# The log-gate sums move ahead of the key gather on GpSimd, and two key sums and the last key turn move later on TensorE

## What was changed

On GpSimd the wait for the gates, the seven adds and the product of the sample's own query and key move from behind the memset of inv_n to ahead of the wait and the gather of the keys; the step "self" moves with them in the order of names. SyncE's first load of the dense ring waits for "n_zero", now GpSimd's last step of these. On TensorE the key sums of head 2 follow the tile ("gz", 0) and those of head 3 the tile ("gz", 2), each one own tile later. The turn of the last key head comes behind joined_and_below(5) and turn_maxima, and VectorE reads the maxima ahead of those keys.

```diff
-KEY_SUMS_AFTER = {("gq", 1): (0,), } | {("gv", h): (h,) for h in range(2, GH)}
+KEY_SUMS_AFTER = {("gq", 1): (0,), ("gz", 0): (2,), ("gz", 2): (3,)}
...
-POOL_STEPS = ("less_row0", "less_row1", "less_row2", "less_row3", "inverse_zero", "q_dec", "past", "n_zero", "self")
+POOL_STEPS = ("less_row0", "less_row1", "less_row2", "less_row3", "inverse_zero", "q_dec", "self", "past", "n_zero")
...
@@ SyncE, ROW_PE and ROW_DVE take the same order: max_turn ahead of turn_k3, max ahead of keys3
                 if u == LAST_RING:
-                    row_need(row_pool, "self")
+                    row_need(row_pool, "n_zero")
...
@@ GpSimd
             pool.tensor_tensor(q_dec[:], q_gdn[:, :, 0:OWNP], e_row, ALU.mult).then_inc(row_pool.sem, 1)
+            pool.wait_ge(S["logf_in"], 16)
+            for a in range(1, PER_LANE):
+                pool.tensor_tensor(logf[:, a], logf[:, a], logf[:, a - 1], ALU.add)
+                pool.drain()
+            pool.tensor_tensor(qk_self[:], q_fox[:, :, OWNC - 1], k_fox[:, :, SEQ], ALU.mult).then_inc(row_pool.sem, 1)
             pool.wait_ge(x_loaded, 16 * NB)
             gather("cache_k", past, "k_in")
...
             pool.memset(inv_n[0:BASE, :, :, BASE:2 * BASE], 0.0).then_inc(row_pool.sem, 1)
-            pool.tensor_tensor(qk_self[:], q_fox[:, :, OWNC - 1], k_fox[:, :, SEQ], ALU.mult)
-            pool.wait_ge(S["logf_in"], 16)
-            for a in range(1, PER_LANE):
-                pool.tensor_tensor(logf[:, a], logf[:, a], logf[:, a - 1], ALU.add)
-                pool.drain()
-            pool.drain().then_inc(row_pool.sem, 1)
...
@@ TensorE
-            done(turn_chunks(4, k_gdn[3]))
             joined_and_below(5)
             turn_maxima()
+            done(turn_chunks(4, k_gdn[3]))
             joined_and_below(6)
...
@@ VectorE
             fox_result(3)
+            all_maxima()
             scaled_keys(3, 4)
-            all_maxima()
             below_maxima()
```

More of the change, by code:

```diff
@@ L200 @@
 DVE_STEPS = ("exponent", "a")
-POOL_STEPS = ("less_row0", "less_row1", "less_row2", "less_row3", "inverse_zero", "q_dec", "past", "n_zero", "self")
-ROW_PE = ("q_all", "halo_s", "halo_turn", "self_s", "turn_k0a", "turn_k0b", "turn_k1", "turn_k2", "turn_k3", "max_turn", "max_all", "sum_all", "values", "dec_sk", "dec_turn",
+POOL_STEPS = ("less_row0", "less_row1", "less_row2", "less_row3", "inverse_zero", "q_dec", "self", "past", "n_zero")
+ROW_PE = ("q_all", "halo_s", "halo_turn", "self_s", "turn_k0a", "turn_k0b", "turn_k1", "turn_k2", "max_turn", "turn_k3", "max_all", "sum_all", "values", "dec_sk", "dec_turn",
           "dec_pv", "outer", "dec_o", "o_sum0", "o_sum1")
 ROW_ACT = ("q_all", "halo_exp", "halo_pt", "halo_cols", "exp", "rows", "o_sq", "o_std0", "o_std1")
-ROW_DVE = ("halo_max", "halo_inv", "self_s", "keys0a", "keys0b", "scored", "keys1", "keys2", "biased", "keys3", "max", "below", "sums", "inverse", "masked", "delta", "dec_mix",
+ROW_DVE = ("halo_max", "halo_inv", "self_s", "keys0a", "keys0b", "scored", "keys1", "keys2", "biased", "max", "keys3", "below", "sums", "inverse", "masked", "delta", "dec_mix",
            "state", "dec_o", "weighed")
```

## The computation

```python
proj = rms_norm(x, norm_mix) @ w_in        # FoX q|k|v|f, GDN q|k|v|a|b|z
# FoX: softmax attention, 8 heads of 64; for a sample also over 1024 cached rows
k_all = concat([past_k, fk]); v_all = concat([past_v, fv])
cum = cumsum(concat([past_lf, log_sigmoid(ff + b_forget)]))
s = q @ k_all.T * scale + (cum_q - cum_k); fox = softmax(mask(s)) @ v_all
# GDN: 4 heads of 128, gated delta rule
q, k = l2_normalize(silu(conv(q))), l2_normalize(silu(conv(k)))
S_t = exp(g_t) * S + beta_t * k_t (v_t - exp(g_t) * S.T @ k_t)^T;  o = S_t.T @ q_t
x = x + concat([fox, rms_norm(o) * silu(z)]) @ w_out
x = x + (silu(conv(h2 @ W_gate)) * (h2 @ W_up)) @ w_down
```

## The kernel as it stood

| | before |
|---|---|
| time, median of 3 runs | 504.93 us (503.8 to 505.76) |
| the profiled execution's own time | 506.99 us |
| its span, slowest core | 505.2 us (cores 502.0 to 505.2) |
| TensorE busy | 480.0 us (95%) |
| VectorE, ScalarE, GpSimd busy | 257.2, 193.1, 119.7 us |
| TensorE's share of the chain that ended last | 70% |

### Its profile

How to read it: one execution, slowest core, us unless ns; L and a number is a source line. 1 busy time by engine, 2 the same in 40 slices (tenths; PEclk the granted TensorE clock), 3 DMA queues, 4 the chain that set the end, 5 groups by cost and what they waited for, 6 DMA issues and landing times.

```text
span 505.2 us, 9682 instructions; the slowest of 8 cores (502.0 to 505.2 us)
## 1 busy us (share of the span) xinstructions
PE 480.0 (95%) x3919; PEld 459.0 (91%) x3919; DVE 257.2 (51%) x627; ACT 193.1 (38%) x346; POOL 119.7 (24%) x162
## 2 busy tenths in 40 slices
PE   6899999999999999999998699899999999999995
PEld 6899998989989999999985488788989999999995
DVE  2865989648766323214123447466456656562002
ACT  4595794656595243002116416424141000002101
POOL 1232302143253211178866070000000000000000
PEclk8799999999999999999999989999999999999999
DMA  8961223022320242310029400429689999997601
GB/s 214 293 199 43 85 83 76 9 84 84 84 70 15 83 114 96 65 61 1 1 70 116 134 1 4 167 92 302 199 293 312 299 290 289 293 292 264 251 4 42
DMA packets 28908, 69.18 MB, mean 137 GB/s; under 512 B 11208, under 2 KB 13520, under 8 KB 28480
## 3 DMA queue, kind: packets, MB, share of 16 engines
q1 hardware_dynamic: 28112, 64.05, 42.5%
q0 software_dynamic: 320, 4.23, 2.7%
q10 hardware_dynamic: 432, 0.28, 0.2%
HBM read 65.84 MB, written 2.72 MB: 136 GB/s over the span
## 4 chain that ended last, share of the span: by engine, by line
PE 70%; POOLq 8%; issue 7%; ACT 5%; DVE 4%; POOL 2%; DMA 2%; DVEq 1%; ACTq 1%; SPq 0%
PE ps L1141 16%; PE ps L189 8%; PE ps L190 8%; PE ps L191 8%; PE ps L1162 8%; POOLq L568 4%; POOLq L571 3%; PE ps L672 3%; PE ps L1074 2%; PE ps L1093 2%; DMA k_fox<-in_x 2%; PE ps L892 2%; PE ps L1108 2%; PE ps L734 1%; PE ps L1086 1%
## 5 line engine op out<-in xcount | busy, mean ns | idle before, releaser
L189 PE MATMUL ps<-x_hi,w_hi 128*128 128x342 f32 x384 | 125.6, 327 | 1.4 <-DVE ext L1480 1.1
L190 PE MATMUL ps<-x_lo,w_hi 128*128 128x342 f32 x384 | 122.8, 320 | 0.0
L191 PE MATMUL ps<-x_hi,w_lo 128*128 128x342 f32 x384 | 122.6, 319 | 0.0
L1141 PE MATMUL ps<-h_ffn,dense_ring 128*128 128x131 f32 (+1 forms) x704 | 79.4, 275 | 0.0
L1141 PEld LDWEIGHTS ps<-h_ffn,dense_ring 128*128 128x128 f32 x704 | 79.2, 191 | 0.0
L189 PEld LDWEIGHTS ps<-x_hi,w_hi 128*128 128x128 f32 x384 | 72.5, 189 | 2.2 <-DVE ext L1480 1.3
L190 PEld LDWEIGHTS ps<-x_lo,w_hi 128*128 128x128 f32 x384 | 72.6, 189 | 0.4
L191 PEld LDWEIGHTS ps<-x_hi,w_lo 128*128 128x128 f32 x384 | 72.5, 189 | 0.0
L549 POOL TENSOR_TENSOR w_lo<-ring,w_hi 128x1024 fp32r<-128x1024 f32 x15 | 37.3, 2488 | 130.7 <-ACT w_hi L1173 130.7
L1518 DVE SCALAR_TENSOR_TENSOR kv_gdn<-ext,gconv,kv_gdn 128x1028 f32<-128x1028 f32 x24 | 41.9, 1748 | 5.8 <-ACT kv_gdn L1173 4.6
L1162 PE MATMUL ps<-f_act,dense_ring 128*128 128x129 f32 x352 | 40.0, 274 | 0.0
(11 more groups left out here) (316 smaller groups left out, 780.7 us busy)
## 6 DMA issues: line engine op xcount, KB each, us to landing
dense_ring<-in_units SPq DMA_DIRECT2D x70, 512.0 KB, 5.4
ring<-in_units SPq DMA_DIRECT2D x32, 512.0 KB, 5.8
v_fox<-in_x SPq DMA_DIRECT2D x2, 684.0 KB, 13.2
owned<-in_x SPq DMA_DIRECT2D x1, 1368.0 KB, 20.5
k_fox<-in_x SPq DMA_DIRECT2D x2, 342.0 KB, 5.9
k_fox<-in_x SPq DMA_DIRECT2D x1, 684.0 KB, 9.2
consts<-in_consts SPq DMA_DIRECT2D x1, 540.5 KB, 15.4
v_fox<-in_x_own SPq DMA_DIRECT2D x1, 536.0 KB, 18.6
```

The source lines that it names most:

```text
L189: pe.matmul(out, w_hi, a_hi, start=first, stop=False)
L190: pe.matmul(out, w_hi, a_lo, start=False, stop=False)
L191: return pe.matmul(out, w_lo, a_hi, start=False, stop=last)
L1141: mm = pe.matmul(ps[:, 2 * (f % 2) + y, 0:cols.stop - cols.start], slot(u)[:, k], h_ffn[:, k, cols], start=k == 0, stop=k == KC - 1)
```

## Timing with the edit

Faster: a run takes 1.1% less time than it did.

| | before | after |
|---|---|---|
| time, median | 504.93 us (503.8 to 505.76) | 498.63 us (498.36 to 500.48) |
| ratio | | 0.9893, 95% interval 0.9875 to 0.9911 |
| the profiled execution's own time | 506.99 us | 498.63 us |
| its span by core | 502.0 to 505.2 us | 493.6 to 496.8 us |
| mean granted TensorE clock by core | 0.974 to 0.984 | 0.985 to 0.993 |

The medians are 6.3 us apart, the ratio says 5.4 us (504.93 x 0.0107); the ratio is an estimate of its own, and here and in the experiments it is not exactly the quotient of the medians. Of the 21 executions of before in the experiments' first group two, of 548 and 565 us, had one half of the chip at a lower clock and are left out of the ratios. The profiled execution of before was 2.1 us above its median, so the two traces differ by 8.4 us and show each step somewhat too large. The slowest core was core 2 before and core 6 after.

The account below looks back on a forecast made before the run. The prediction took TensorE, busy 95% of the span, to bound the kernel: 504.9 - 4.9 - 2.3 = 497.7 us, with about 0.7 us returning as short waits, so 498.4 us, range 496.3 to 501.8 us.

Parts of the forecast that it names:

- The main mechanism: TensorE's wait for GpSimd's step "self" ahead of the self scores goes once the gate adds precede the key gather: all 4.9 us.
- The step that failed: Between GpSimd's first and second gate add: its instruction stream waits behind the key gather's packets, a hole of 10.07 us.
- the strongest way to slower: GpSimd's 10 us hole falls inside the moved adds, key gather goes out 10 us later, about 508 us; slower 0.02.
- The key sums: On TensorE, a 2.0 us own tile fills each wait of 1.1 to 1.2 us ahead of the key sums: gives 2.3 us.
- waits that would turn up again on ScalarE or VectorE: Some of the gain returns as short waits on ScalarE or VectorE, about 0.7 us.
- The order of the last turn and the maxima: The changed order of the last key turn and the maxima was put at 0 to 0.5 us either way.

## Looking back

### Why the prediction was right, and where it was not

The time was forecast at 498.4 us and measured at 498.63 us, and the direction is right. The main mechanism held: TensorE's wait for GpSimd's gate sums went away. One explanation is wrong, two terms have other sizes and one is missing; that the sum came within 0.3 us is luck, as the errors cancelled.

**The main cause: a wait of 1.2 to 4.9 us on TensorE for GpSimd's gate sums.** The prediction took the wait off the end whole. That is right. With the gate adds moved alone the kernel took 500.38 us against 504.58 us, ratio 0.9927, and the wait was 0 on all cores. The adds had stood behind the gather of the cached keys; ahead of it they ran in 2.25 us, and placing the gather behind them did no harm: on the slowest core it went out at 272.20 us, landed at 283.4 us, and GpSimd's products on its data began at 287.48 us, when VectorE released them.

**The step that failed: why GpSimd had stood still.** The prediction read the 10.07 us of idle time between the first and the second add as GpSimd's instruction stream waiting behind the gather's packets. It was the drain with which the kernel orders each add behind the one before: on GpSimd it did not finish before the indirect gather issued ahead of it had landed. With the adds left behind the gather, but each waiting on a semaphore in place of a drain, all seven ran in 1.88 us while the gather was under way, and the kernel took 500.02 us (ratio 0.9922), as much as with the adds moved. With one drain put right behind the gather in the changed kernel, GpSimd stood still for 9.88 us, until 283.64 us, with the landing at 283.47 us. The prediction had the evidence and took only half of it: that the idle time ended with the landing was seen, that the next instruction in the code was a drain was not weighed. The Trainium skill says in "Runtime: NRT & Kernel Launch", section "Instruction fetch mechanics", that an engine fetches its next block of instructions by DMA while it runs the current one; by that rule a gather need not hold an engine up. The trace without the drains agrees: on core 0 the adds were done at 276.2 us and the gather landed at 282.5 us.

The wrong explanation also made the strongest way to slower, that the idle time would fall inside the moved adds, delay the gather by 10 us and make the kernel take 508 us. It could not: the idle time goes with a drain behind a gather under way, and the moved adds had only the small gather of the gates ahead of them, for which they wait anyway.

**The wait was taken at the size of one core.** 4.9 us is the wait of core 2, the slowest before. The others waited 3.2, 1.4, 2.9, 3.2, 2.8, 1.2 and 3.3 us; the median of the eight is 3.0 us.

**A term was missing: the clock behind the wait.** After the wait TensorE's granted clock was 0.50 from 289 to 293 us and 0.58 to 296 us on core 2, and with the wait gone it was 1.00 there on all cores. The self scores, the sample's eight small products that had waited, took 1.85 us before and 0.96 us after, and the first product with the values 3.52 and 1.96 us. From the start of the self scores to the start of the first product with the values the median over the cores fell from 2.8 to 1.7 us, and from there to the start of the chain over the eight chunks from 33.9 to 32.3 us: 2.7 us that no term of the sum had. It more than made up for what the wait was over-sized (4.9 - 3.0 = 1.9 us). The Trainium skill's "TensorE: Matmul & The Clock Gate", Part 1, says that the clock is halved or full by how busy TensorE has been lately; the trace agrees, with a granted clock of 1.00 from 280 to 284 us, where TensorE was busy throughout, and of 0.50 behind the idle time.

**The key sums gave 1.3 us and not 2.3 us.** TensorE had waited 1.1 to 1.2 us ahead of the L2 sums of each of two key heads. The prediction let a tile over the core's own tokens, 2.0 us, fill each of these waits. The first is gone. The second is not: by the code the sums of head 3 wait until ScalarE has read the turned values of head 1 out of the same banks. ScalarE ended that at 142.67 us before (core 2) and 142.52 us after (core 6), and the sums began 0.1 us later, at 142.78 and 142.62 us. So 0.7 us were left, as TensorE also came earlier by what the first wait gave; and 0.2 to 0.3 us turned up at a turn of values. 2.3 - 0.7 - 0.3 = 1.3 us. The prediction had set aside 0.7 us for waits that would turn up again on ScalarE or VectorE; the waits in this paragraph and the 0.2 us of the next come to 1.2 us. Alone, the sums did not move the time (504.65 us against 504.58 us), and the wait for GpSimd with half clock behind it still stood after them, at up to 2.8 us; how their 1.3 us were lost is not settled. With the gates moved they seem to pay: the gates and the sums together gave a ratio of 0.9872 on one chip, the gates alone 0.9927 on another; as the whole change gave 0.9893 and 0.9851 on two occasions, that difference does not give their size.

**The order of the last turn and the maxima**, put at 0 to 0.5 us either way, was not told apart from nothing: 0.2 us more of waiting on TensorE, a stretch from the first product with the values to the chain of 32.34 us with it and 32.29 us without it, and 497.95 us with it against 499.4 us without it, with intervals of the ratios that overlap (0.9828 to 0.9875 and 0.9854 to 0.989).

**The sum, by the two traces:** 3.0 us of waiting, 2.7 us of clock and 1.3 us of sums are 7.0 us of the medians over the cores, where the prediction had 4.9 + 2.3 - 0.7 = 6.5 us. 1.1 us more came behind the start of the chain (171.4 to 170.3 us to the last product), where five cores had one more stretch of half clock before and three after. That part varies from execution to execution: in the first execution of the changed kernel it fell on cores 1, 3 and 6, in the repeated one on cores 0, 2, 5 and 6, with a median of 171.0 us. The traces differ by 8.4 us and the timed medians by 6.3 us, so not all of this is in every execution, and the time is that of the slowest of eight cores.

### What to carry to other kernels

In this kernel a drain on GpSimd behind an indirect DMA was a wait for that DMA, in two places: put small arithmetic that others need ahead of the gather, or order it by semaphores, which here gave the same 0.8% without moving anything. Where an engine idles with "issue" as its releaser, compare the end of the idle time with the landings of its own transfers on all cores, and look at what instruction stands next in the code, drains too. Look for half clock behind a wait on TensorE and count it with the wait, and take its size over all cores, not from the slowest.

### What the runs showed of the hardware that was not expected

- The instruction behind a GpSimd drain began 0.13 to 0.21 us after the landing of the indirect gather ahead of it, on all eight cores, before with the drain between the adds and in the changed kernel with a drain right behind the gather (a gather of 2 MB, 9.5 to 14.6 us). The small gather of the gates behaved alike: on core 0 before, it landed at 265.05 us and the memset behind the next drain ran at 265.18 us. Arithmetic without a drain ran during the gather.
- Seven dependent adds of 8 elements in each partition took 2.25 us with drains and 1.88 us with semaphores between them.
- A short idle time on TensorE was followed by half clock on some cores and not on others. Before, cores 1 and 6 had a mean clock of 0.86 from 284 to 296 us with waits of 1.4 and 1.2 us, first full behind the wait and half from 290 us on; both had already had half clock shortly before (0.94 from 255 to 284 us). With the key sums alone moved, core 6 waited 1.8 us and had 1.00 from 278 to 300 us.
